# Rows of 432 elements in the gate/up buffers, and every stage's buffers 32 bytes further

## The chip, the core and the metric

The kernel runs on one core of one Trainium2 chip. The metric is the device time in microseconds (us) of one execution. Five engines work side by side: PE (TensorE, the matmuls; PEld is its loading of weights), DVE (VectorE), ACT (ScalarE), POOL (GpSimd) and SP (SyncE, which here only issues transfers). They read and write SBUF, 128 partitions with an address of their own each, and PSUM, into which the matmuls accumulate. A byte address below is an address within a partition.

## What is computed

One layer of an encoder over 2064 + 528 tokens (two requests, each with 16 learned tokens ahead), width 1024, then a last RMSNorm. In float32:

```python
u = rmsnorm(h, norm1_g); z = u @ w_in              # 1024 -> 1792
mix = [conv(z), pool(z), fourier(z)], each RMS-normalised
h = h + (mix * mix_g) @ w_out                      # 1024 -> 1024
v = rmsnorm(h, norm2_g); gu = v @ w_gate_up        # 1024 -> 5632
gate, up = gu[..., :2816], gu[..., 2816:]
y = rmsnorm(h + (silu(gate) * up) @ w_down, final_g)
```

## The kernel before

**Stages.** They run one after the other: `project` (input projection with convolution and pooling), `fourier`, `outproj` (output projection, second norm), and `swiglu`, which holds the gate/up stage and the down stage. Every float32 operand is split into a high and a low part, and `split_product` (L79 to L83) makes three matmuls of each product: L81 takes the high weights and the high moving operand, L82 the high weights and the low moving operand, L83 the low weights and the high moving operand. So each matmul of the kernel reads 128 x 128 weights and one moving row of N elements in each partition. In a row of the trace the moving operand or the weights may stand first; here is which is which:

| stage | weights (128 columns of a row) | moving row, N elements |
|---|---|---|
| projection | w_in_hi, w_in_lo | u_hi, u_lo, 512 |
| Fourier | xf_folded_hi, xf_folded_lo | table_hi, table_lo, 344 |
| output projection | v_hi, v_lo | w_panel_hi, w_panel_lo, 512 |
| gate/up | gu_hi, gu_lo | v_form_hi, v_form_lo, 428 or 424 |
| down | act_hi, act_lo | gu_hi, gu_lo, 512 |

**Gate/up and down.** Both use a scheme of seven products of half-size blocks ("forms") in place of eight. The gate/up stage goes three times over 1280 token columns in all, 428, 428 and 424 of them at a time (`HALVES`). Within a time, for each of 11 pairs of output blocks, seven forms and two sides y (gate and up), it runs one unit: four k-blocks, three matmuls each, so 12 matmuls into one PSUM bank (L1985 to L1995). That makes 3 x 11 x 14 = 462 units, 5544 matmuls. Between the units VectorE and ScalarE read the banks, make silu and the products, and split the next weights. The down stage runs 2310 matmuls of 512 columns (L2010 to L2013), whose weights are the activation forms act_hi and act_lo, and whose moving rows are gu_hi and gu_lo, the ring of eight slots that held the weights before.

**Buffers.** SBUF buffers stand one behind the other in each partition in the order of their allocation, each start rounded up to 32 bytes; what a stage allocates is free again after it. `build` (L2016) first allocates four small buffers for the whole kernel, the last of which is mix_tails (17120, 192 bytes). The stages' own buffers begin at byte 17312. In `swiglu` HM (L1482) is the row length of everything that holds token columns: s1, u2, u3, silu, act_left and act_right [128, 2, HM], act_sums [128, 3, HM], v_raw [128, 5, 4, HM] and the two form buffers v_form_hi and v_form_lo [128, 7, 4, HM]: seven forms of four rows k. With HM = 428 a row is 1712 bytes. The loops use the first n = 428 or 424 elements of a row. v_raw and the form buffers are freed after gate/up, and the buffers of the down stage (h_even, act_raw, y_junk, act_hi, y_tiles, act_lo) lie over them; three fillers, "gap_after_...", whose sizes follow from HM (L1521 to L1529), put act_raw at the start of v_form_hi and act_lo at the start of v_form_lo.

Starts of the matmuls' operands, in bytes:

| buffer | start | modulo 64 | modulo 512 |
|---|---|---|---|
| gu_raw, gu_hi, gu_lo | 17312, 33696, 50080 | 32, 32, 32 | 416, 416, 416 |
| v_form_hi, v_form_lo | 126496, 174432 | 32, 32 | 32, 352 |
| act_hi, act_lo | 147040, 174432 | 32, 32 | 96, 352 |
| w_in_hi, w_in_lo (projection) | 17312, 74656 | 32, 32 | 416, 416 |
| u_hi, u_lo (projection) | 132000, 148384 | 32, 32 | 416, 416 |
| w_panel_hi, w_panel_lo | 33696, 50080 | 32, 32 | 416, 416 |
| v_hi, v_lo (output projection) | 66464, 82848 | 32, 32 | 416, 416 |
| table_hi, table_lo (Fourier), rows of 1376 bytes | 182304, 190560 | 32, 32 | 32, 96 |
| xf_folded_hi, xf_folded_lo | 121824, 146400 | 32, 32 | 480, 480 |

The functions with the lines that the change touches:

Of the kernel before, what the change touches and what calls it, by code (L numbers as in the profile page):

```python
# [25 lines left out]
F32 = mybir.dt.float32  # L26
F32R = mybir.dt.float32r

P = 128
# [33 lines left out]
HALVES = (428, 428, 424)  # L63
# [5 lines left out]
UNIT_RING = 8  # L69
# [1404 lines left out]
def swiglu(nc, c, gu, dn, half, eps):  # L1474
# [4 lines left out]

    HM, SLOTS, AHEAD = max(HALVES), UNIT_RING, 6  # L1482
    ITER, UNITS = GU_ITER, FORMS * HF
    ALL = UNITS * len(PAIRS)
    A11, A21, A22, A12, AX = range(5)
# [530 lines left out]
def build(nc, c):  # L2016
    with ExitStack() as ctx:
        ident = ctx.enter_context(nc.sbuf_tensor("ident_sb", [P, P], F32))
        half = ctx.enter_context(nc.sbuf_tensor("minus_half_sb", [P, 12], F32))
        eps = ctx.enter_context(nc.sbuf_tensor("eps_sb", [P, 1], F32))  # L2020

        tail = ctx.enter_context(nc.sbuf_tensor("mix_tails_sb", [P, 6, HALO], F32))
        tail_stored = ctx.enter_context(nc.semaphore("tail_stored"))
        gu = Forms(nc, ctx, "gate_up_sums", c["w_gu_q"], c["gu_sums"], 4)
        dn = Forms(nc, ctx, "down_sums", c["w_down_q"], c["down_sums"], 2)
        project(nc, c, gu, ident, half, eps, tail, tail_stored)
        with ExitStack() as early:
            feed = Feed(nc, early, c)
            fourier(nc, c, feed, tail_stored)
            outproj(nc, c, feed, ident, half, eps)  # L2030
        swiglu(nc, c, gu, dn, half, eps)
# [88 lines left out]
```

## Time and profile before

| | |
|---|---|
| median of 3 runs | 2538.41 us (2533.21 to 2539.73) |
| profiled execution | 2538.45 us |
| its span, from the first to the last instruction | 2536.9 us |
| granted TensorE clock, mean, as a share of full speed | 0.973 |

The profile is one execution, recorded by the hardware. "Busy" is the time in which an engine has at least one instruction under way. Matmuls are pipelined: the next one starts while the one before still drains, so the duration given for a matmul (some 0.35 us) is longer than the time from its start to the next start (some 0.19 us). How long a row of matmuls takes is read from starts, in the timeline. PEclk is the granted clock as a share of 2.4 GHz: 1.00 is 2.4 GHz, 0.50 is 1.2 GHz.

### The profile page before, as it was taken

What the parts mean: (1) busy time and instruction counts of PE and PEld (TensorE: products, weight loads), DVE (VectorE), ACT (ScalarE), POOL (GpSimd) and SP (SyncE); (2) the same over time, 40 slices, a digit from 0 to 9 for tenths busy, and PEclk for the clock granted to TensorE, in tenths of its full rate; (3) what the DMA queues carried; (4) which work ended last, traced back from release to release, by engine and by line L of the source; (5) the groups of instructions that cost most, each with busy time, mean ns of one, the idle gap of its engine ahead of it and who ended that gap; (6) DMA issues with size and microseconds to landing.
All of it is one profiled execution on the core that took longest, in us unless ns stands there. A gap on an engine that the chain in (4) does not pass through costs nothing. (4 is left out here: it accounts for less than half of the span.)

```text
span 2536.9 us, 32588 instructions
## 1 busy us (share of the span) xinstructions
PE 2411.9 (95%) x11786; PEld 2152.6 (85%) x11786; DVE 1547.4 (61%) x2312; ACT 902.9 (36%) x1486; POOL 360.1 (14%) x509
## 2 busy tenths in 40 slices
PE   6999999788999689999999999999999999999997
PEld 4887888677888589999999999899999788888886
DVE  4444545555878475565865556855556575686775
ACT  4121211142343343333433333433333333444543
POOL 0110110006444001111011111111111000100101
PEclk9999999887999899999999999999999999999999
DMA  5656872265566456667577765555554776687874
GB/s 184 212 132 167 215 200 61 92 201 199 195 253 216 154 185 206 213 215 199 185 224 221 220 199 163 162 180 177 181 171 142 251 237 189 211 304 222 268 231 138
DMA packets 216058, 492.95 MB, mean 194 GB/s; under 512 B 27552, under 2 KB 60866, under 8 KB 207469
## 3 DMA queue, kind: packets, MB, share of 16 engines
q1 hardware_dynamic: 188301, 358.99, 43.3%
q0 software_dynamic: 27616, 132.11, 17.5%
q8 instruction: 85, 1.39, 0.2%
q14 instruction: 56, 0.46, 0.1%
HBM read 395.90 MB, written 164.31 MB: 221 GB/s over the span
## 5 line engine op out<-in xcount | busy, mean ns | idle before, releaser
L81 PE MATMUL gu_bank<-v_form_hi_sb,gu_hi_sb 128*128 128x428 f32 (+1 forms) x1848 | 663.1, 359 | 38.1 <-DVE gu_lo_sb L1811 17.1
L82 PE MATMUL gu_bank<-v_form_lo_sb,gu_hi_sb 128*128 128x428 f32 (+1 forms) x1848 | 661.0, 358 | 0.0
L83 PE MATMUL gu_bank<-v_form_hi_sb,gu_lo_sb 128*128 128x428 f32 (+1 forms) x1848 | 660.6, 357 | 0.0
L1716 ACT ACTIVATE gu_hi_sb<-gu_raw_sb 128x512 fp32r<-128x512 f32 x462 | 285.9, 628 | 360.0 <-PE gu_bank L83 360.0
L1811 DVE TENSOR_TENSOR gu_lo_sb<-gu_raw_sb,gu_hi_sb 128x512 fp32r<-128x512 f32 x462 | 311.1, 686 | 157.8 <-ACT gu_hi_sb L1716 157.8
L81 PEld LDWEIGHTS gu_bank<-v_form_hi_sb,gu_hi_sb 128*128 128x128 f32 x1848 | 349.5, 189 | 57.5 <-issue 23.3
L83 PEld LDWEIGHTS gu_bank<-v_form_hi_sb,gu_lo_sb 128*128 128x128 f32 x1848 | 349.7, 189 | 11.3
L82 PEld LDWEIGHTS gu_bank<-v_form_lo_sb,gu_hi_sb 128*128 128x128 f32 x1848 | 349.8, 189 | 11.0
L82 PE MATMUL gu_bank<-gu_lo_sb,act_hi_sb 128*128 128x512 f32 x770 | 303.4, 394 | 0.0
L81 PE MATMUL gu_bank<-gu_hi_sb,act_hi_sb 128*128 128x512 f32 x770 | 301.8, 392 | 0.0
L83 PE MATMUL gu_bank<-gu_hi_sb,act_lo_sb 128*128 128x512 f32 x770 | 298.8, 388 | 0.0
L1900 DVE TENSOR_TENSOR gu_lo_sb<-gu_raw_sb,gu_hi_sb 128x1024 fp32r<-128x1024 f32 x116 | 141.4, 1219 | 150.3 <-ACT gu_hi_sb L1752 150.3
L1752 ACT ACTIVATE gu_hi_sb<-gu_raw_sb 128x1024 fp32r<-128x1024 f32 x116 | 122.6, 1057 | 287.8 <-PE gu_bank L83 287.8
L81 PE MATMUL proj_bank<-u_hi_sb,w_in_hi_sb 128*128 128x512 f32 x480 | 188.7, 393 | 7.6 <-DVE u_lo_sb L459 6.5
L83 PE MATMUL proj_bank<-u_hi_sb,w_in_lo_sb 128*128 128x512 f32 x480 | 188.1, 392 | 0.0
L82 PE MATMUL proj_bank<-u_lo_sb,w_in_hi_sb 128*128 128x512 f32 x480 | 188.0, 392 | 0.0
L1679 POOL DMA_DIRECT2D act_forms<-act_left_sb x66 | 36.5, 552 | 998.2 <-DVE act_sums_sb L1861 998.2
L81 PEld LDWEIGHTS gu_bank<-gu_hi_sb,act_hi_sb 128*128 128x128 f32 x770 | 144.5, 188 | 33.8
L83 PEld LDWEIGHTS gu_bank<-gu_hi_sb,act_lo_sb 128*128 128x128 f32 x770 | 144.5, 188 | 32.3
L82 PEld LDWEIGHTS gu_bank<-gu_lo_sb,act_hi_sb 128*128 128x128 f32 x770 | 144.8, 188 | 28.7
L1905 DVE TENSOR_TENSOR act_lo_sb<-act_raw_sb,act_hi_sb 128x384 fp32r<-128x384 f32 (+1 forms) x231 | 132.0, 595 | 8.2 <-ACT act_hi_sb L1761 8.1
L81 PE MATMUL out_bank<-w_panel_hi_sb,v_hi_sb 128*128 128x512 f32 x320 | 129.5, 405 | 5.2 <-DVE h_sb L1347 5.2
(190 smaller groups left out, 3295.1 us busy)
## 6 DMA issues: line engine op xcount, KB each, us to landing
gu_raw_sb<-gu_sums SPq DMA_DIRECT2D x264, 256.0 KB, 3.9
gu_raw_sb<-w_gu_q SPq DMA_DIRECT2D x198, 256.0 KB, 2.7
gu_sums<-w_gu_q POOLq DMA_DIRECT2D x24, 1408.0 KB, 14.2
gu_raw_sb<-down_sums SPq DMA_DIRECT2D x132, 256.0 KB, 3.6
act_raw_sb<-act_forms SPq DMA_DIRECT2D x154, 192.0 KB, 3.7
gu_raw_sb<-w_down_q SPq DMA_DIRECT2D x99, 256.0 KB, 3.3
w_raw_sb<-w_panels SPq DMA_DIRECT2D x40, 512.0 KB, 3.5
act_raw_sb<-act_forms SPq DMA_DIRECT2D x77, 256.0 KB, 4.1
```

What stands on the lines that cost most here:

```text
L81: pe.matmul(out, w[0], x[0], start=first, stop=False, skip_group_check=True)
L82: pe.matmul(out, w[0], x[1], start=False, stop=False, skip_group_check=True)
L83: return pe.matmul(out, w[1], x[0], start=False, stop=last, skip_group_check=True)
L1679: pool.dma_start(c["act_forms"][f, m, :, at:at + n], src[:, 0:n]).then_inc(a_stored, 16)
L1716: act.activation(w_hi[:, s, :], raw[:, s, :], ACT.Copy).then_inc(w_hi_made, 1)
L1752: act.activation(w_hi[:, s:e, :], raw[:, s:e, :], ACT.Copy).then_inc(w_hi_made, 1)
L1811: dve.tensor_tensor(w_lo[:, s, :], raw[:, s, :], w_hi[:, s, :].bitcast(F32), ALU.subtract)\
L1900: dve.tensor_tensor(w_lo[:, s:e, :], raw[:, s:e, :], w_hi[:, s:e, :].bitcast(F32), ALU.subtract)\
L1905: dve.tensor_tensor(a_lo[:, s, 0:w], a_raw[:, s, 0:w], a_hi[:, s, 0:w].bitcast(F32), ALU.subtract)\
```

## The change

HM becomes the next multiple of 16 above the longest of the three column counts, 432, so a row of the gate/up buffers has 1728 bytes = 27 x 64. The last four elements of a row are neither written nor read. The fillers grow with it: gap_after_v_raw from 368 to 448 elements, gap_after_junk from 16 to 64, gap_after_y_tiles from 704 to 768. A small unused buffer of 32 bytes is allocated behind mix_tails, so all buffers of all stages start 32 bytes further, those behind the wider rows in `swiglu` further still. No instruction, wait or transfer is added or taken away.

```diff
@@ swiglu
-    HM, SLOTS, AHEAD = max(HALVES), UNIT_RING, 6
+    HM, SLOTS, AHEAD = -(-max(HALVES) // 16) * 16, UNIT_RING, 6
@@ build
         tail = ctx.enter_context(nc.sbuf_tensor("mix_tails_sb", [P, 6, HALO], F32))
+        ctx.enter_context(nc.sbuf_tensor("gap_after_tails_sb", [P, 8], F32))
         tail_stored = ctx.enter_context(nc.semaphore("tail_stored"))
```

The starts that follow from the allocation order: gu_raw, gu_hi, gu_lo 17344, 33728 and 50112 (0 modulo 64, 448 modulo 512); v_form_hi 127072 and v_form_lo 175456 (32 modulo 64); act_hi 147808 and act_lo 175456 (both 32 modulo 64 and 352 modulo 512). In the other stages every start is 32 more.

## Rows read from the trace of the kernel before

**Rows 1.** The page: its span, and part 1, busy time and share of each engine

```profile
span 2536.9 us, 32588 instructions
...
PE 2411.9 (95%) x11786; PEld 2152.6 (85%) x11786; DVE 1547.4 (61%) x2312; ACT 902.9 (36%) x1486; POOL 360.1 (14%) x509
```

**Rows 2.** Windows by stage: stretch, length, PE, PEld, DVE, ACT, POOL, PEclk, DMA, GB/s

```profile
850.00:1995.00 1145.00, 1104.77 (x5640) 1060.26 (x5639) 705.39 (x1106) 430.08 (x714) 137.31 (x248) 0.98 0.61 194
1995.00:2525.00 530.00, 526.92 (x2303) 431.99 (x2301) 358.32 (x501) 238.49 (x374) 34.76 (x64) 1.00 0.71 228
```

**Rows 3.** Waits, 910 to 1980: waiter, releaser: total us, times, longest

```profile
PE gu_bank L81 <- DVE u_sb L1877: 6.9, 3, 2.7
```

**Rows 4.** Lines by form: tile, shape, count, busy us, mean ns, idle before

```profile
L81 PE MATMUL gu_bank<-v_form_hi_sb,gu_hi_sb 128*128 128x428 f32 x1232 | 442.9, 360 | 32.1 <-DVE gu_lo_sb L1811 17.1 <-DVE u_sb L1877 6.9 <-ACT s_sb L1735 5.1
...
L82 PE MATMUL gu_bank<-gu_lo_sb,act_hi_sb 128*128 128x512 f32 x770 | 303.4, 394 | 0.0
L81 PE MATMUL gu_bank<-gu_hi_sb,act_hi_sb 128*128 128x512 f32 x770 | 301.8, 392 | 0.0
L83 PE MATMUL gu_bank<-gu_hi_sb,act_lo_sb 128*128 128x512 f32 x770 | 298.8, 388 | 0.0
...
L81 PE MATMUL gu_bank<-v_form_hi_sb,gu_hi_sb 128*128 128x424 f32 x616 | 220.2, 357 | 6.0 <-DVE u_sb L1877 6.0
```

**Rows 5.** Windows of the stretches counted, and one at the lower clock

```profile
145.60:210.60 65.00, 65.00 (x288) 53.83 (x287) 28.14 (x45) 8.94 (x16) 13.21 (x16) 1.00 0.79 182
...
546.56:555.80 9.24, 9.24 (x60) 9.14 (x59) 3.86 (x5) 3.30 (x5) 1.07 (x2) 1.00 0.75 222
...
817.14:847.00 29.86, 29.86 (x133) 24.72 (x132) 19.20 (x23) 4.24 (x4) 3.18 (x1) 1.00 0.06 19
...
930.13:962.70 32.57, 32.57 (x169) 31.33 (x169) 19.04 (x33) 11.53 (x20) 3.87 (x7) 1.00 0.55 188
...
1257.30:1260.50 3.20, 3.20 (x11) 2.96 (x10) 3.13 (x5) 0.25 (x2) 0.00 (x0) 0.50 0.09 22
...
1722.66:1755.06 32.40, 32.40 (x169) 31.37 (x169) 18.97 (x33) 11.51 (x20) 3.74 (x7) 1.00 0.58 177
```

**Rows 6.** Timeline of PE, projection, Fourier, output projection: start us, us, instruction

```profile
145.61 0.40 PE L82 MATMUL proj_bank<-u_lo_sb,w_in_hi_sb 128*128 128x512 f32 x1
...
210.45 0.39 PE L83 MATMUL proj_bank<-u_hi_sb,w_in_lo_sb 128*128 128x512 f32 x1
...
546.56 0.32 PE L82 MATMUL dft_bank<-table_lo_sb,xf_folded_hi_sb 128*128 128x344 f32 x1
...
555.67 0.32 PE L83 MATMUL dft_bank<-table_hi_sb,xf_folded_lo_sb 128*128 128x344 f32 x1
...
817.14 0.40 PE L81 MATMUL out_bank<-w_panel_hi_sb,v_hi_sb 128*128 128x512 f32 x1
...
846.85 0.39 PE L83 MATMUL out_bank<-w_panel_hi_sb,v_lo_sb 128*128 128x512 f32 x1
```

**Rows 7.** Timeline of PE, gate/up and down at the full clock

```profile
930.13 0.36 PE L82 MATMUL gu_bank<-v_form_lo_sb,gu_hi_sb 128*128 128x428 f32 x1
...
962.54 0.40 PE L81 MATMUL gu_bank<-v_form_hi_sb,gu_hi_sb 128*128 128x428 f32 x1
...
1722.67 0.35 PE L82 MATMUL gu_bank<-v_form_lo_sb,gu_hi_sb 128*128 128x424 f32 x1
...
1754.90 0.39 PE L81 MATMUL gu_bank<-v_form_hi_sb,gu_hi_sb 128*128 128x424 f32 x1
...
1993.02 0.39 PE L81 MATMUL gu_bank<-gu_hi_sb,act_hi_sb 128*128 128x512 f32 x1
...
2521.53 0.39 PE L83 MATMUL gu_bank<-gu_hi_sb,act_lo_sb 128*128 128x512 f32 x1
```

**Rows 8.** Timeline of PE in gate/up at the lower clock

```profile
1257.55 0.56 PE L83 MATMUL gu_bank<-v_form_hi_sb,gu_lo_sb 128*128 128x428 f32 x1
...
1260.04 0.56 PE L81 MATMUL gu_bank<-v_form_hi_sb,gu_hi_sb 128*128 128x428 f32 x1
```

## The prediction

> **What bounds the kernel.** I read the page first: 2536.9 us of span, with TensorE busy for 95% of it [rows 1]. The sums by stage follow [rows 2]: the gate/up stage and the down stage fill 1675 of the 2537 us, and in the down stage TensorE is busy for all but 3 us. The waits of the gate/up stage say how much of it TensorE stands still: 6.9 us in three waits for VectorE, the one kind of wait that the view gives for it there [rows 3]. So in these two stages the time is the number of matmuls times the time from one start to the next, and nothing else ends later. The counts are 3 x 1232 matmuls of 428 columns, 3 x 616 of 424 and 3 x 770 of 512 [rows 4]. The durations in that view overlap their successors, so they are no rate; the rate comes from starts.
>
> **The rate of each stage.** Each stretch used here has the full granted clock, 2.4 GHz [rows 2, 5], and no wait inside it; the count is that of rows 5 less the one matmul already in flight at its start.
> - Projection, 512 columns: 287 starts, so 286 steps, from 145.61 to 210.45: 226.7 ns [rows 6].
> - Output projection, 512: 131 steps in 29.71 us: 226.8 ns [rows 6].
> - Fourier, 344: 58 steps in 9.11 us: 157.1 ns [rows 6].
> - Gate/up, 428: 167 steps in 32.41 us: 194.1 ns [rows 7].
> - Gate/up, 424: 167 steps in 32.23 us: 193.0 ns [rows 7].
> - Down, 512: 2309 steps from 1993.02 to 2521.53: 228.9 ns [rows 7].
>
> At 2.4 columns per ns these are 544.1, 544.3, 377.0, 465.8, 463.2 and 549.4 column times. Take the columns off: 32.1, 32.3 and 33.0 are left in the first three, 37.8, 39.2 and 37.4 in the last three. So a matmul with weights of its own costs its columns and 32 more, and **gate/up and down pay another 5 to 7 columns each**. At the lower clock, 1.2 GHz (granted 0.50 for a few us after TensorE had waited 2.7 us for VectorE [rows 3, 5]), gate/up takes 2.49 us for 7 steps, 355.7 ns or 427 columns [rows 8]: there both disappear. Something that delivers operands at a fixed pace is late at the full clock only. All that the change can touch on TensorE is this excess: 3696 x 5.8/2.4 ns = 8.9 us, 1848 x 7.2/2.4 = 5.5 us, 2310 x 5.4/2.4 = 5.2 us, together 19.6 us of 2538.
>
> **Where the operands lie.** The three clean stages have every row at a multiple of 32 bytes, and within one stage the hi and lo weights start at the same place modulo 512 bytes (projection 416 and 416, output projection 416 and 416, Fourier 480 and 480). The others break one of the two. In gate/up a form's row is 1712 bytes, so rows k = 0, 1, 2, 3 of the moving operand start at 32, 16, 0 and 48 modulo 64: half of them lie across a 32-byte boundary. In down all rows are at 32 modulo 64, but the weights act_hi start at 96 and act_lo at 352 modulo 512. Its three lines differ, though their shapes are equal: 392, 394 and 388 ns [rows 4].
>
> **What the change does to that.** It adds and removes no instruction, wait or transfer; every loop still runs over n = 428 or 424 elements, so the sole price is in addresses.
> 1. Rows of 1728 bytes = 27 x 64. All rows of one form buffer now start alike modulo 64. With the shift and the larger small buffers v_form_hi moves from byte 126496 to 127072 and v_form_lo from 174432 to 175456: every row of both is at 32 modulo 64, none at 16 or 48.
> 2. The 32 bytes. gu_raw, gu_hi, gu_lo (and w_in, u, w_panel, v) go from 32 to 0 modulo 64. All buffers of the projection, the Fourier stage and the output projection move together, so the distances between moving and weight rows stay; I cost these stages at nothing. What hides an error here is nothing: PE is the bound there too, and the nearest row with a misfit, down, shows 5.4 columns, so the cost could be 1440 + 960 matmuls (5 blocks of 12 and of 8 panels, 24 each) x 2.2 ns = 5 us; a gain there is bounded by the 32 columns, taken up under the rivals.
> 3. In down, act_hi moves from 147040 to 147808 and act_lo from 174432 to 175456: both are now at 352 modulo 512, alike as in the clean stages. The moving rows gu_hi and gu_lo go to 448.
>
> Working: gate/up with 424 columns, nearest row the Fourier stage, which like it has a column count that is a multiple of 8 and rows at multiples of 32 bytes: excess from 7.2 to about 1 column, 6.2/2.4 x 1848 = 4.8 us. With 428 columns the bounds are 460 (columns and 32) and 464: in down the three steps sum to 3 x 549.4 = 1648 = 103 x 16 columns, in the projection one step is 34 x 16, so steps of equal alignment may come in multiples of 16, and 464 is the next. 460 gives 8.9 us, 464 gives 1.8/2.4 x 3696 = 2.8 us; no row is nearer to either end, so I take the middle, 5.9 us. Down: from 549.4 to 544.3, the output projection's, 5.1/2.4 x 2310 = 4.9 us, or nothing if the hi/lo misfit is not its cause. Sum 4.8 + 5.9 + 4.9 = 15.6 us.
>
> Does something else become late? VectorE is busy 58% and ScalarE 35% in gate/up [rows 5], and 68% and 45% in down [rows 2]; TensorE gets 1 to 1.5% faster there, which neither notices. The engines' own accesses to the wider rows keep their element counts. The DMAs move the same bytes; their share of 0.55 to 0.71 there [rows 2, 5] rises by 1%. The tail after the last matmul, some 15 us [rows 1, 7], is unchanged.
>
> The profiled execution took 2538.45 us, 1.6 over its span, and the median of the three runs is 2538.41; so 2538.45 - 15.6 = **2522.9 us**.
>
> **Rivals.**
> - *No effect.* The excess belongs to the column counts and the order of the buffers, not to rows at 16 modulo 32. For it: down has no such rows and pays 5.4 columns all the same [rows 7]. Against: the 344-column stage is clean [rows 6]. Time 2536 to 2541. The Trainium skill (SBUF — State Buffer, Specifications (TRN2)) gives SBUF lines of 16 bytes, with a penalty for each crossing into a new one; rows of 1712 bytes already start on such a line and fill 107 of them, so by that rule this rival holds and the change gives nothing. The trace speaks half against it: the columns cost 1 per 1/2.4 ns in the clean stages whatever the line.
> - *Multiples of 16.* Uniform rows lock every step to 464 columns, for 428 and 424 alike: 2.8 us gained, 0.8/2.4 x 1848 = 0.6 us lost, and down gains 4.9 or nothing: 2531 or 2536. For it: the multiples of 16 above. Against: the Fourier stage steps by 377, which is none.
> - *Slower: the new pairing collides.* Now moving rows and weights agree modulo 64 in projection, output projection and down (32 and 32). Afterwards gate/up has moving rows at 32 and weights at 0, down the reverse. If such a pair makes every matmul wait as the dearest of down's three lines does (394 ns against a mean of 391.3 [rows 4], so 549.4 + 6.5, an excess of 12), the prices are 6.2 x 3696, 4.8 x 1848 and 6.6 x 2310 columns: 9.5 + 3.7 + 6.4 = 19.6 us, 2558. It decides once gate/up's step is above 194.5 ns. For it: in gate/up's old rows k = 0 and k = 2 mixed both pairings and the stage was not clean; against: in the Fourier stage rows alternate between 32 and 0 against weights at 32, and it is clean.
> - *The 32 columns shrink too.* No row has such weights at 0 modulo 64, so they might come in faster: half of the 32 columns on the 7854 matmuls of gate/up and down and the 2400 of the projections is 10,254 x 16/2.4 ns = 68 us, so 2455 to 2470. Against: the gap is the same 32 or 33 at 344 and at 512 columns. The Trainium skill (TensorE: Matmul & The Clock Gate, Step-by-step: what each phase is for) has weights come through a read port of their own that takes nothing from the running matmul; by it neither the weights' address nor this rival would matter, and the 32 columns that each step shows speak against the rule as it stands.
>
> **How the numbers follow.** The forecast has 45%, with an own range of 2519 (428 columns at 460) to 2528 (down unchanged). No effect 20%, multiples of 16 17%, slower 13%, shrinking gap 5%. The range 2515 to 2545 leaves out the last, and most of the slower case. About 0.3% (7.6 us) is what a measurement of this kernel can tell from no change. Faster by more: 45 + 5 + 7 of the multiples (those at 2531 or under) = 57%. Within: 20 + 10 = 30%. Slower: 13%.
>
> **What would show it.** The steps from start to start: 424 columns near 190.3 ns, 428 between 191.7 and 193.3, down 226.8 with its three lines equal; projection and output projection still 226.7, Fourier 157. A 428 step of 193.3 with 424 at 193.3 is the second rival, above 194.5 the third. The forecast is wrong if gate/up keeps 194 and 193, which means that 32-byte boundaries aren't what costs the columns; step 3 is wrong alone if down keeps 228.9.

## The result, and the profile after

The changed kernel takes 2549.07 us (median of 16 runs, 2540.26 to 2555.83) against 2537.90 for the kernel before (16 runs, 2533.21 to 2547.39). The ratio is 1.0039, with a 95% interval from 1.0029 to 1.0050: slower by 0.4%, where 2522.9 was forecast. The profiled execution took 2551.33 us, 12.9 more than that of before.

The page of the changed kernel, its span and the busy time of each engine, to be read against [rows 1]:

```profile
span 2549.7 us, 32588 instructions
...
PE 2425.7 (95%) x11786; PEld 2154.6 (85%) x11786; DVE 1547.7 (61%) x2312; ACT 902.4 (35%) x1486; POOL 359.8 (14%) x509
```

The number of instructions is the same, and every engine but TensorE is busy for as long as before. TensorE's matmuls are busy 13.8 us longer. The lines of the down stage by form, to be read against [rows 4] (after the shape: count, busy us, mean ns of one, idle time before):

```profile
L83 PE MATMUL gu_bank<-gu_hi_sb,act_lo_sb 128*128 128x512 f32 x770 | 307.2, 399 | 0.0
L82 PE MATMUL gu_bank<-gu_lo_sb,act_hi_sb 128*128 128x512 f32 x770 | 303.4, 394 | 0.0
L81 PE MATMUL gu_bank<-gu_hi_sb,act_hi_sb 128*128 128x512 f32 x770 | 301.8, 392 | 0.0
```

L81 and L82 kept their 392 and 394 ns; L83 went from 388 to 399. What that makes in steps from start to start is in the timeline of PE: first and last matmul of down, and the stretches of gate/up that stand in [rows 7]:

```profile
931.90 0.36 PE L82 MATMUL gu_bank<-v_form_lo_sb,gu_hi_sb 128*128 128x428 f32 x1
...
964.28 0.39 PE L81 MATMUL gu_bank<-v_form_hi_sb,gu_hi_sb 128*128 128x428 f32 x1
...
1725.63 0.35 PE L82 MATMUL gu_bank<-v_form_lo_sb,gu_hi_sb 128*128 128x424 f32 x1
...
1757.90 0.39 PE L81 MATMUL gu_bank<-v_form_hi_sb,gu_hi_sb 128*128 128x424 f32 x1
...
1995.66 0.40 PE L81 MATMUL gu_bank<-gu_hi_sb,act_hi_sb 128*128 128x512 f32 x1
...
2534.42 0.40 PE L83 MATMUL gu_bank<-gu_hi_sb,act_lo_sb 128*128 128x512 f32 x1
```

Down: 2309 steps in 538.76 us are 233.33 ns, or 560.0 columns at 2.4 GHz, against 228.89 ns before. The 16 columns over "columns plus 32" (I call this the **excess** from here on) are exact. That is 538.76 - 528.51 = 10.25 us, most of the loss. The clock has no part in it; the windows view of the stage gives 1.00:

```profile
1996.00:2534.00 538.00, 538.00 (x2308) 432.81 (x2307) 357.90 (x500) 237.90 (x372) 34.35 (x61) 1.00 0.70 226
```

Gate/up: in the two stretches 167 steps take 32.38 and 32.27 us, 193.9 and 193.2 ns, where 194.1 and 193.0 were read before. Over all starts of the stage (some 3590 steps of 428 columns and 1815 of 424 at the full clock and without a wait) the mean excess went from 5.9 to 7.0 columns with 428 and from 7.3 to 7.7 with 424: 1.6 + 0.4 = 2.0 us lost. Together with down that is 12.2 of the 12.9 us. The projections and the Fourier stage kept theirs, some 1 column or less before and after.

### The profile page after: what moved, and what is told of

It is laid out like the page before. It is cut to its first block and busy times, and to the rows that moved or that the text cites. A ratio compares the mean times of both kernels' runs of the same rounds, so it can differ in the third digit from the quotient of the medians.

```text
span 2549.7 us, 32588 instructions
## 1 busy us (share of the span) xinstructions
PE 2425.7 (95%) x11786; PEld 2154.6 (85%) x11786; DVE 1547.7 (61%) x2312; ACT 902.4 (35%) x1486; POOL 359.8 (14%) x509
## 5 line engine op out<-in xcount | busy, mean ns | idle before, releaser
L81 PE MATMUL gu_bank<-v_form_hi_sb,gu_hi_sb 128*128 128x428 f32 (+1 forms) x1848 | 663.8, 359 | 36.1 <-DVE gu_lo_sb L1811 16.9
L82 PE MATMUL gu_bank<-v_form_lo_sb,gu_hi_sb 128*128 128x428 f32 (+1 forms) x1848 | 662.5, 359 | 0.0
L83 PE MATMUL gu_bank<-v_form_hi_sb,gu_lo_sb 128*128 128x428 f32 (+1 forms) x1848 | 660.9, 358 | 0.0
L81 PEld LDWEIGHTS gu_bank<-v_form_hi_sb,gu_hi_sb 128*128 128x128 f32 x1848 | 349.8, 189 | 56.1 <-issue 21.7
L83 PEld LDWEIGHTS gu_bank<-v_form_hi_sb,gu_lo_sb 128*128 128x128 f32 x1848 | 349.8, 189 | 12.3
L82 PEld LDWEIGHTS gu_bank<-v_form_lo_sb,gu_hi_sb 128*128 128x128 f32 x1848 | 350.0, 189 | 10.8
L83 PE MATMUL gu_bank<-gu_hi_sb,act_lo_sb 128*128 128x512 f32 x770 | 307.2, 399 | 0.0
L82 PE MATMUL gu_bank<-gu_lo_sb,act_hi_sb 128*128 128x512 f32 x770 | 303.4, 394 | 0.0
L81 PE MATMUL gu_bank<-gu_hi_sb,act_hi_sb 128*128 128x512 f32 x770 | 301.8, 392 | 0.0
L81 PE MATMUL proj_bank<-u_hi_sb,w_in_hi_sb 128*128 128x512 f32 x480 | 188.8, 393 | 7.7 <-DVE u_lo_sb L459 6.6
L82 PE MATMUL proj_bank<-u_lo_sb,w_in_hi_sb 128*128 128x512 f32 x480 | 188.1, 392 | 0.0
L83 PE MATMUL proj_bank<-u_hi_sb,w_in_lo_sb 128*128 128x512 f32 x480 | 187.9, 391 | 0.0
L82 PEld LDWEIGHTS gu_bank<-gu_lo_sb,act_hi_sb 128*128 128x128 f32 x770 | 144.5, 188 | 37.7
L81 PEld LDWEIGHTS gu_bank<-gu_hi_sb,act_hi_sb 128*128 128x128 f32 x770 | 144.5, 188 | 34.4
L83 PEld LDWEIGHTS gu_bank<-gu_hi_sb,act_lo_sb 128*128 128x128 f32 x770 | 144.5, 188 | 33.2
L81 PE MATMUL out_bank<-w_panel_hi_sb,v_hi_sb 128*128 128x512 f32 x320 | 130.1, 407 | 7.2 <-DVE h_sb L1347 7.2
```

Source lines behind the costliest of these rows:

```text
L81: pe.matmul(out, w[0], x[0], start=first, stop=False, skip_group_check=True)
L82: pe.matmul(out, w[0], x[1], start=False, stop=False, skip_group_check=True)
L83: return pe.matmul(out, w[1], x[0], start=False, stop=last, skip_group_check=True)
```

## The experiments

**The theory.** What differs between the clean stages and the others is not where a row starts, nor whether the hi and the lo weights start alike, but the **distance** from the start of the weights to the start of the moving row, modulo 256 bytes. It is 0 in both projections, before (all at 416 modulo 512) and after (all at 448). In down it was 64 (416 - 96 and 416 - 352, modulo 256) and became 96 (448 - 352). Its rivals: the place of the moving rows themselves (gu_hi and gu_lo went from 32 to 0 modulo 64), the pairing modulo 64 that the prediction names, and step 3 of the prediction (hi and lo weights unlike). One stage doesn't fit the theory in this form: the starts of the Fourier stage and its rows of 1376 bytes give all eight multiples of 32 as distances, and it is clean with its 344 columns.

The kernels that were executed more than once, at a glance; "excess" is in columns, in gate/up for the longer and the shorter column count. The steps of down are last start minus first start over 2309. The others (act_hi256, act32, act_mixed, sweep_down, sweep_forms) have one execution each and are read from their traces alone.

| kernel | down: distance, step (excess) | gate/up: distances | excess | median us | ratio to before, 95% interval |
|---|---|---|---|---|---|
| before | 64, 228.9 ns (5.3) | mixed, steps of 16 | 5.9 / 7.3 | 2537.90 | |
| changed | 96, 233.3 (16.0) | mixed, steps of 64 from 32 | 7.0 / 7.7 | 2549.07 | 1.0039 [1.0029, 1.0050] |
| shift32 | 64, 228.9 (5.3) | as before | 5.8 / 7.2 | 2539.21 | 1.0000 [0.9987, 1.0014] |
| rows432 | 96, 233.3 (16.0) | as changed | 7.4 / 7.9 | 2551.43 | 1.0044 [1.0028, 1.0060] |
| act_rel0 | 0, 226.7 (0.0) | as changed | 7.0 / 7.7 | 2535.97 | 0.9989 [0.9973, 1.0005] |
| act0_only | 0, 226.7 (0.0) | as before | 6.0 / 7.3 | 2532.42 | 0.9980 [0.9968, 0.9992] |
| forms448 | 0, 226.7 (0.0) | 0 | 6.5 / 4.4 | 2531.46 | 0.9976 [0.9966, 0.9987] |
| cols432 | 0, 226.7 (0.0) | 0, columns 432 / 416 | 5.9 / 2.8 | 2527.54 | 0.9960 [0.9945, 0.9975] |
| cols448 | 0, 226.7 (0.0) | 0, columns 448 / 416 | 14.6 / 3.4 | 2535.50 | 0.9991 [0.9981, 1.0000] |
| best | 0, 226.7 (0.0) | 128 / 192 | 17.3 / -7.7 | 2540.80 | 1.0013 [1.0002, 1.0025] |
| forms0_192 | 0, 226.7 (0.0) | 0 / 192 | 7.9 / -7.8 | 2525.83 | 0.9942 [0.9925, 0.9959] |
| forms96 | 0, 226.7 (0.0) | 96 / 192 | 4.8 / -7.8 | 2520.77 | 0.9923 [0.9907, 0.9939] |

**shift32: the 32 bytes alone.** The unused buffer of the change, with rows of 428.

> Only the 32 bytes, rows stay at 428 elements. Theory (distance): what costs is the distance from the start of the weights to the start of the moving row, modulo 256 bytes. All distances are those of the kernel before: down 64 bytes, step 228.9 ns, gate/up 194.1 and 193.0 ns, 2538 us. Rival (place): the moving rows gu_hi and gu_lo at 0 in place of 32 modulo 64 make down slow: step 233.3 ns, 2548 us.

The timeline of PE in this kernel, first and last matmul of down:

```profile
1997.07 0.39 PE L81 MATMUL gu_bank<-gu_hi_sb,act_hi_sb 128*128 128x512 f32 x1
...
2525.58 0.39 PE L83 MATMUL gu_bank<-gu_hi_sb,act_lo_sb 128*128 128x512 f32 x1
```

528.51 us, to the hundredth that of before. All operands of all stages have moved by 32 bytes together, gu_hi and gu_lo to 0 modulo 64 among them, and no stage shows it. The place of the moving rows by itself is out.

**rows432: the rows alone.** HM rounded up to 432, without the unused buffer.

> Only the rows of 432, no 32 bytes. In down the moving rows stay at 416 modulo 512 and the weights go to 320, so the distance is 96 bytes, as in the changed kernel. Theory (distance): down 233.3 ns, gate/up as in the changed kernel, 194.5 and 193.3 ns, 2549 us. Rival (place): gu_hi and gu_lo lie as before, so down keeps 228.9 ns, and only gate/up's 2 us are added: 2540 us.

The same two rows of the timeline of this kernel:

```profile
1997.09 0.39 PE L81 MATMUL gu_bank<-gu_hi_sb,act_hi_sb 128*128 128x512 f32 x1
...
2535.86 0.40 PE L83 MATMUL gu_bank<-gu_hi_sb,act_lo_sb 128*128 128x512 f32 x1
```

538.77 us, 233.33 ns: the whole loss is here, though gu_hi and gu_lo lie as before. The wider rows have moved act_hi and act_lo, which are laid over the form buffers, and with them the distance to 96.

**act_rel0: the changed kernel with down's weights 96 bytes further.** The buffers that lie between and behind them (act_raw, y_junk, y_tiles and on) move along.

```diff
         sb("gap_after_v_raw", [P, V_RAW - 2 * PAIRS[0][1] * D])
+        sb("gap_before_act", [P, 24])
```

> The changed kernel with act_raw, act_hi, act_lo and what follows 96 bytes further, so that weights and moving rows of down start alike modulo 256, as in both projections. Theory (distance): down 226.8 ns, 2310 x 6.5 ns = 15 us less than the changed kernel, 2534 us. Rival (place): gu_hi and gu_lo stay at 0 modulo 64, so 233.3 ns and 2549 us. Rival (distance modulo 64 only, the pairing that the prediction names): as in the kernel before, whose distance is 0 modulo 64 too: 228.9 ns, 2539 us.

The same two rows of the timeline of this kernel:

```profile
1993.65 0.40 PE L81 MATMUL gu_bank<-gu_hi_sb,act_hi_sb 128*128 128x512 f32 x1
...
2517.06 0.39 PE L83 MATMUL gu_bank<-gu_hi_sb,act_lo_sb 128*128 128x512 f32 x1
```

523.41 us, 226.68 ns: the step of the projections, 15.35 us less than in the changed kernel; its median lies 13 us under the changed kernel's. The pairing modulo 64 is out too: a distance of 64 (the kernel before) and of 0 (here) are the same modulo 64, and the steps differ by 5.3 columns.

**act_hi256: step 3 of the prediction by itself.** In the kernel before, act_hi (and y_tiles behind it) 256 bytes further, so that act_hi and act_lo start alike modulo 512.

```diff
-        sb("gap_after_junk", [P, FREED * 4 * HM - RING_SIZE - D])
+        sb("gap_after_junk", [P, FREED * 4 * HM - RING_SIZE - D + 64])
-        sb("gap_after_y_tiles", [P, V_FORM - FREED * 4 * HM - RING_SIZE - 2 * D])
+        sb("gap_after_y_tiles", [P, V_FORM - FREED * 4 * HM - RING_SIZE - 2 * D - 64])
```

> The kernel before with act_hi alone 256 bytes further, so that act_hi and act_lo both start at 352 modulo 512. This is step 3 of the prediction by itself: it expects down at 226.8 ns and its three lines equal. Theory (distance modulo 256): all distances stay 64 modulo 256, so 228.9 ns and the same three unequal lines.

The same two rows of the timeline of this kernel:

```profile
1997.76 0.39 PE L81 MATMUL gu_bank<-gu_hi_sb,act_hi_sb 128*128 128x512 f32 x1
...
2526.27 0.39 PE L83 MATMUL gu_bank<-gu_hi_sb,act_lo_sb 128*128 128x512 f32 x1
```

528.51 us again, and the lines by form still give 392, 394 and 388 ns (steps with an excess of 6, 12 and -2 columns). Whether the two weights start alike modulo 512 is worth nothing here, and a move by 256 bytes changes nothing, so the period can be 256.

**act32: the kernel before with down's weights 32 bytes further.** The same edit as in act_rel0, with 8 elements.

> The kernel before with the buffers of down's weights 32 bytes further: distance 32 for all of down. Theory (distance): as slot 7 of the run with eight distances, 16 columns, 233.3 ns, 10 us more than before. Rival (the nearer to 0, the cheaper; the 16 of that slot came from its neighbours): between 0 and 5.4 columns, 227 to 229 ns.

The same two rows of the timeline of this kernel:

```profile
1992.95 0.39 PE L81 MATMUL gu_bank<-gu_hi_sb,act_hi_sb 128*128 128x512 f32 x1
...
2531.72 0.40 PE L83 MATMUL gu_bank<-gu_hi_sb,act_lo_sb 128*128 128x512 f32 x1
```

538.77 us, 233.33 ns, excess 16.0. So 32 bytes from the clean place cost three times as much as 64. Nearness to 0 is no guide. The run also rules out the place of the weights by itself: act_hi and act_lo start at bytes 147072 and 174464 here and in shift32 alike, and down steps by 233.3 ns here and by 228.9 there, where the moving rows lie 32 bytes further.

**act_mixed: act_hi at 0, act_lo at 96.** act_hi starts 64 bytes further than in the kernel before, act_lo 224.

> The kernel before with act_hi at distance 0 and act_lo at distance 96 in down. Theory (distance), if the weights that are loaded while a matmul runs collide with its moving row: only the matmul of L82, during which act_lo is loaded, is dear, 16 columns or so, the other two 0, on average 5 columns, 228.9 ns. If it is a matmul's own weights that count, L83's step is the dear one. Rival (hi and lo have to start alike): all three lines dear, 233 ns or more.

The same two rows of the timeline of this kernel:

```profile
1993.28 0.40 PE L81 MATMUL gu_bank<-gu_hi_sb,act_hi_sb 128*128 128x512 f32 x1
...
2532.04 0.40 PE L83 MATMUL gu_bank<-gu_hi_sb,act_lo_sb 128*128 128x512 f32 x1
```

538.76 us, 16.0 columns on average, as if all three were at 96. By line the steps have an excess of 10, 24 and 14 columns. Here my theory failed in both of its forms: with one matmul in three at a dear distance the three together are as dear as if all were. The excess isn't a price of each matmul by itself; it looks as if the sequence settles into one **rhythm** (a pattern of steps that repeats), and here into the dear one. The rival named the result, 233 ns, but likeness of hi and lo isn't what makes a stage clean: in act32 they start alike modulo 256, and it is as dear. That unlike starts add a cost of their own is not ruled out.

**sweep_down: eight distances in one kernel.** In the kernel before, both buffers 64 bytes further, so that slot 0 is at distance 0, and their rows 32 bytes longer, so that each slot is 32 bytes off the one ahead of it.

```diff
+        sb("gap_before_act", [P, 16])
...
-        a_hi = sb("act_hi", [P, SLOTS, UNIT], F32R)
+        a_hi = sb("act_hi", [P, SLOTS, UNIT + 8], F32R)
...
-        a_lo = sb("act_lo", [P, SLOTS, UNIT], F32R)
+        a_lo = sb("act_lo", [P, SLOTS, UNIT + 8], F32R)
```

> The kernel before, with rows of 2080 in place of 2048 bytes in act_hi and act_lo, so that the eight slots of down's weights lie at distances of 0, 224, 192, ... 32 bytes (modulo 256) from the moving rows. Theory (distance modulo 256): excess over columns plus 32 of 0 columns at 0, 5.4 at 64 and 16 at 96, as in the runs so far, the other five distances between 0 and 16; the stage takes between 523.8 and 539.2 us. Rival (the rows' own start, or one common distance for all, decides): all eight slots cost the same.

Excess by slot, mean of the steps from the fourth of each unit on (some 170 steps per slot):

| distance | 0 | 32 | 64 | 96 | 128 | 160 | 192 | 224 |
|---|---|---|---|---|---|---|---|---|
| excess | 0.0 | 16.4 | 4.2 | 17.0 | 14.1 | 19.7 | 16.6 | 15.5 |

Two units in the timeline of this kernel, nine steps each; the first two rows belong to a slot at distance 0, the others to one at 96:

```profile
2017.12 0.39 PE L83 MATMUL gu_bank<-gu_hi_sb,act_lo_sb 128*128 128x512 f32 x1
...
2019.16 0.40 PE L83 MATMUL gu_bank<-gu_hi_sb,act_lo_sb 128*128 128x512 f32 x1
...
2031.04 0.39 PE L83 MATMUL gu_bank<-gu_hi_sb,act_lo_sb 128*128 128x512 f32 x1
...
2033.14 0.40 PE L83 MATMUL gu_bank<-gu_hi_sb,act_lo_sb 128*128 128x512 f32 x1
```

2.04 and 2.10 us for nine steps: 226.7 and 233.3 ns, a few us apart in one stage. 0 is the clean distance, 64 the next; the other six cost 14 to 20 columns. Within this run no buffer moves and the excess goes with the slot, so other buffers that moved in the runs above are not its cause. The kernel before had the second best of eight and the change a poor one: six of the eight places would have lost about what it lost, so where a move that doesn't look at this distance lands is a matter of luck, and the odds were for a loss. The whole stage took 535.71 us.

**act0_only: the kernel before with the one thing mended.** act buffers 64 bytes further, distance 0 in down, all else as before.

> The kernel before with the buffers of down's weights 64 bytes further and nothing else: distance 0 in down, gate/up as before. Theory (distance): down 226.8 ns, 4.9 us less: 2533 us. Rival (the 4.9 us come back elsewhere, down's transfers being nearer): 2538 us.

Measured 2532.42 us, ratio 0.9980 [0.9968, 0.9992], down at 226.7 ns. The 4.9 us that step 3 had promised can be had, by another move of the same buffers than the change made.

**forms448: distance 0 in gate/up too.** Rows of 448 elements in the two form buffers of the kernel before, and a filler of 128 bytes ahead of them. 1792 bytes = 7 x 256, so every row k of every form has the same distance.

```diff
+    ROW, PAD = 448, 32
...
+            early("gap_before_forms", [P, PAD])
-            vf_hi, vf_lo = (early(n, [P, FORMS, 4, HM], F32R) for n in ("v_form_hi", "v_form_lo"))
+            vf_hi, vf_lo = (early(n, [P, FORMS, 4, ROW], F32R) for n in ("v_form_hi", "v_form_lo"))
```

> The kernel before with rows of 448 elements (1792 bytes = 7 x 256) in the two form buffers alone and 128 bytes ahead of them: every distance in gate/up and in down is 0 modulo 256. Theory (distance): down 226.8 ns (4.9 us less), gate/up with 428 columns between 191.7 and 193.3 ns and with 424 between 190.0 and 193.3 ns (2.4 to 14.4 us less): 2519 to 2531 us. Rival (distance modulo 64 only): down keeps 228.9, gate/up 194.5 and 193.3 as in the changed kernel: 2540 us. Rival (place): 2538 us.

2531.46 us, the upper end of what the theory gave. Down is clean, gate/up isn't: 6.5 columns with 428, 4.4 with 424. Two stretches of 428 columns in the timeline of this kernel, 143 and 150 steps:

```profile
996.07 0.36 PE L83 MATMUL gu_bank<-v_form_hi_sb,gu_lo_sb 128*128 128x428 f32 x1
...
1023.71 0.36 PE L82 MATMUL gu_bank<-v_form_lo_sb,gu_hi_sb 128*128 128x428 f32 x1
...
1301.24 0.36 PE L82 MATMUL gu_bank<-v_form_lo_sb,gu_hi_sb 128*128 128x428 f32 x1
...
1330.64 0.36 PE L82 MATMUL gu_bank<-v_form_lo_sb,gu_hi_sb 128*128 128x428 f32 x1
```

The first takes 193.3 ns a step, 464 columns = 29 x 16, excess 4.0; the second 196.0 ns, excess 10.4. Same lines, same addresses, same clock. In each the pattern of steps repeats unchanged, for up to hundreds of steps. It changes only late in a turn (the 14 units of one pair of output blocks), where a unit mostly begins with a single longer step, or at a wait; that the longer step causes the change is not shown. With 424 columns the two rhythms have an excess of 0 and of 8. So gate/up at distance 0 has two stable rhythms with 428 columns, and two with 424.

**cols432 and cols448: other column counts at distance 0.** The 1280 columns cut into 432, 432, 416 and into 448, 416, 416 (HALVES, SEQ_AT and TOKEN_AT accordingly), form rows of 448. To make room, cols448 also frees mix_tails before `swiglu` and lays three small buffers elsewhere; all distances stay 0.

> The kernel with form rows of 448 elements and all distances 0, and the 1280 token columns cut into 432, 432 and 416 in place of 428, 428 and 424. Theory (distance, and steps that lock at multiples of 16 columns): 432 + 32 = 29 x 16 and 416 + 32 = 28 x 16, so no excess in any start phase: 193.3 and 186.7 ns, gate/up 14.5 us and down 4.9 us less than before, 2519 us. Rival (gate/up's rest of 4 to 6 columns has nothing to do with the column count): 196.0 and 188.5 ns, 2532 us.

Measured 2527.54 us, between the two: 416 columns have an excess of 0 or 4 in most units, mean 2.8, but 432 keep 5.9 (3 to 9 from unit to unit). A multiple of 16 in "columns plus 32" is not the condition.

> All distances 0, form rows of 448 elements, and the token columns cut into 448, 416 and 416. The projections and down are clean at 512 columns, and 512 + 32 = 17 x 32; the third of 416 columns in the run with 432 came down to an excess of 0 to 4 columns, the thirds of 432 (432 + 32 = 14.5 x 32) kept 6. Theory (distance 0, and columns plus 32 a multiple of 32): 448 + 32 = 15 x 32 and 416 + 32 = 14 x 32, steps of 200.0 and 186.7 ns, at most 4 columns more for 416: gate/up 8 to 14.5 us and down 4.9 us less than before, 2518 to 2525 us. Rival (gate/up has an excess of its own whatever the columns and distances): 6 columns on average, gate/up as before, 2533 us.

Measured 2535.50 us; this theory fell as well. A stretch of 448 columns, 143 steps:

```profile
1060.69 0.37 PE L83 MATMUL gu_bank<-v_form_hi_sb,gu_lo_sb 128*128 128x448 f32 x1
...
1090.24 0.37 PE L82 MATMUL gu_bank<-v_form_lo_sb,gu_hi_sb 128*128 128x448 f32 x1
```

206.6 ns are 496 columns, an excess of 16 at distance 0. What is clean with 512 columns in down is dear with 448 in gate/up: the good distance seems to depend on the column count (the two stages differ in other things too).

**sweep_forms: seven distances in gate/up.** As forms448, with 32 bytes more from form to form; in a turn the forms come in the order of their distances.

> Rows of 448 elements as in forms448, with 32 bytes more between the forms, so that form t of gate/up lies at distance 32 t from its weights, 0 to 192 modulo 256. Theory (distance): lowest at t = 0 (4 to 10 columns with 428, 0 to 8 with 424), as high as 16 at the distances that are dear in down (32, 96, 160, 192). Rival (in gate/up the column count alone sets the excess): all seven forms within 2 columns of each other, 6.5 with 428 and 4.4 with 424. As a by-product act_hi lies at distance 160 and act_lo at 0 in down: 16 columns if a mixture is as dear as in the run with 0 and 96.

The forms are far from alike. With 428 columns the excess is 4.0 in every turn at 32, 96 and mostly 160, about 9 at 64, and 0 (mean 0.5) at 128; with 424 it is 8 at 96 and 128, 0 at 160, and -8 at 192. Two stretches without a wait, 18 steps with 428 at 128 and 6 with 424 at 192:

```profile
1570.37 0.35 PE L83 MATMUL gu_bank<-v_form_hi_sb,gu_lo_sb 128*128 128x428 f32 x1
...
1573.82 0.35 PE L83 MATMUL gu_bank<-v_form_hi_sb,gu_lo_sb 128*128 128x428 f32 x1
...
1781.77 0.35 PE L82 MATMUL gu_bank<-v_form_lo_sb,gu_hi_sb 128*128 128x424 f32 x1
...
1782.88 0.35 PE L82 MATMUL gu_bank<-v_form_lo_sb,gu_hi_sb 128*128 128x424 f32 x1
```

The last is 1.11 us for 6 steps, 185 to 187 ns: fewer than 32 columns over the column count, so the 32 are no floor. As a by-product down, with act_hi at 160 and act_lo at 0, has 8.0 columns, not 16: a mixture isn't always as dear as its dearest distance (19.7 at 160 in sweep_down).

**best, forms0_192, forms96: choosing distances for gate/up.** The token columns are gone through in thirds, two of 428 columns and one of 424. All three kernels have down at 0 and the third of 424 columns at 192, and differ in the distance of the 428 columns, 128, 0 and 96. OFF puts the columns of a third so many elements further into the rows of 448. The edit of forms96:

```diff
+    ROW, PAD = 448, 56
+    OFF = (0, 0, 24)
...
-                                        [v[:, AT[f], k, 0:n] for v in (vf_hi, vf_lo)],
+                                        [v[:, AT[f], k, OFF[i // HF]:OFF[i // HF] + n] for v in (vf_hi, vf_lo)],
```

> Down at distance 0; form rows of 448 elements with all forms at distance 128 for the thirds of 428 columns, and the operands of the third of 424 columns 16 elements further in their rows, so at distance 192. These are the cheapest distances of the run with 32 bytes more from form to form: excess 0.4 columns with 428 at 128 and -8 with 424 at 192. Theory (distance and column count together set the excess, whatever form it is): 428 columns 191.8 ns, 424 columns 186.7 ns, down 226.8: 3696 x 2.3 + 1848 x 6.3 + 2310 x 2.1 ns = 25 us less than before, 2513 us. Rival (that run's cheap forms were cheap only because their neighbours lay otherwise): gate/up as with distance 0, some 4 to 6 columns, 2531 us.

2540.80 us: 424 columns kept their -8, but 428 at 128, the cheapest form of the sweep, settled at an excess of 20 in the whole of the first third and most of the second. 143 steps of it, 200.0 ns each:

```profile
993.34 0.36 PE L83 MATMUL gu_bank<-v_form_hi_sb,gu_lo_sb 128*128 128x428 f32 x1
...
1021.94 0.36 PE L82 MATMUL gu_bank<-v_form_lo_sb,gu_hi_sb 128*128 128x428 f32 x1
```

The name that I gave this kernel was wrong. In a part of the second third the same addresses ran at 0. So 128 has a rhythm at 0 and one at 20. That in the sweep the form before it had led into the cheap one would fit, but isn't shown.

> The same with the thirds of 428 columns at distance 0, as in the run with all distances 0, and the third of 424 at 192. Theory: 428 columns as in that run, 6.5 columns on average, 194.4 ns, 0.9 us more than before; 424 columns 186.7 ns, 11.3 us less; down 5.0 us less: 2523 us. Rival (which state the 428 columns settle in is decided by what runs before them and can change with any shift): 4 to 10 columns, 2519 to 2529 us.

2525.83 us: 428 columns at 0 went between 4 and 10 as in forms448, 7.9 on average, 424 stayed at -8.

> Down at distance 0; all forms at distance 96 for the thirds of 428 columns and at 192 for the third of 424. In the run with 32 bytes more from form to form, the 428-column steps at 32 and 96 locked at 464 columns (4 over columns plus 32) in every turn, those at 128 and 0 did not stay at one value; the uniform 424 columns at 192 stayed at -8. Theory (distance and column count set the locked steps; distances with one locked step keep it when all forms have them): 428 columns 193.3 ns, 424 columns 186.7, down 226.8: 2.7 + 11.3 + 5.0 us less than before, 2519 us. Rival (a uniform distance can settle in a dear state that the neighbours prevented, as with 128): 428 at 12 columns or more, 200 ns, 2537 us or more.

2520.77 us, ratio 0.9923 [0.9907, 0.9939], near the 2519 expected: faster than the kernel before by 0.8% and than the changed one by 28 us. The timeline of this kernel, 143 steps with 428, 143 with 424, and all of down:

```profile
997.69 0.36 PE L83 MATMUL gu_bank<-v_form_hi_sb,gu_lo_sb 128*128 128x428 f32 x1
...
1025.34 0.36 PE L82 MATMUL gu_bank<-v_form_lo_sb,gu_hi_sb 128*128 128x428 f32 x1
...
1723.12 0.35 PE L81 MATMUL gu_bank<-v_form_hi_sb,gu_hi_sb 128*128 128x424 f32 x1
...
1749.82 0.35 PE L83 MATMUL gu_bank<-v_form_hi_sb,gu_lo_sb 128*128 128x424 f32 x1
...
1983.97 0.39 PE L81 MATMUL gu_bank<-gu_hi_sb,act_hi_sb 128*128 128x512 f32 x1
...
2507.38 0.39 PE L83 MATMUL gu_bank<-gu_hi_sb,act_lo_sb 128*128 128x512 f32 x1
```

193.3 ns (464 columns), 186.7 ns (448) and 226.7 ns (544). The 428 columns hold their 4 columns nearly throughout (mean 4.8). Most of the gain is that of the 424 columns, from 7.3 to -7.8: some 11.6 us. The waits of TensorE for VectorE's u_sb hardly grew. In the kernel before (first row) and in this one (total us, times, longest):

```profile
PE gu_bank L81 <- DVE u_sb L1877: 12.9, 4, 6.0
...
PE gu_bank L81 <- DVE u_sb L1881: 13.8, 5, 6.0
```

## Why the prediction was wrong

**What held.** The bound, the rates and the excess of each stage before the change. Addresses alone moved the time, and nothing else became late. There was also something to gain, 18 us in forms96.

**What held in part.** The 19.6 us of excess were taken for all that addresses can move. They bound neither side: the excess of down rose to 16 columns, and the 424 columns gained 11.6 us in forms96 where the prediction saw 5.5 to be had, since the 32 columns are no floor. Multiples of 16 columns, as the second rival had it, were measured for 544, 560, 464, 448, 496 and 480; but 470, 460 and 456 (424 columns at distance 0) are none, though all distances of their forms are alike. [rows 3] doesn't show all of the stage's waits: its window, 910 to 1980, leaves out its start and the wait of 6.0 us that [rows 4] has with 424 columns. The changed kernel has that wait too (6.0 us), so it has no part in the error.

**Step 3, down, minus 4.9 us: wrong in sign, 10.25 us lost.** This is the step that failed most. The prediction compared the hi weights with the lo weights and found them unlike modulo 512; act_hi256 shows that this costs nothing. The quantity that counts in down stood in the same table, one row further: weights against the moving row, modulo 256. It was 0, 0 in the clean projections and 64 in down, and the change made it 96. The first step also treated a clean row as a property of the row, a multiple of 32 bytes; but the same 512 columns at a multiple of 32 bytes cost 0, 5.3 or 16 columns by the distance alone.

**Steps 1 and 2, gate/up, minus 10.7 us: 2.0 us lost.** Rows of 1728 bytes did bring every row to 32 modulo 64, and that was worth nothing: 193.9 and 193.2 ns are the sign by which the prediction itself said it would be wrong. 1728 is 192 modulo 256, so the distances still change from row to row, now in steps of 64 from 32 in place of steps of 16. rows432 shows that the loss comes with the rows; why this set costs 7.0 columns stays open, since three of its four distances (32, 96 and 160) cost some 4 each with 428 columns in sweep_forms, and 224 was not tried there. The middle between 460 and 464 columns was an average of two guesses; the stage stayed at 467 columns a step with 428 and 464 with 424. Even all distances at 0 would have given 1 us there, not 10.7 (forms448: excess 6.5 and 4.4, so 0.9 us lost and 2.1 gained).

**The rivals.** The third named the mechanism, moving rows against weights, and the side; it had the period wrong (64), so it read the kernel before as well paired and expected gate/up to lose more than down. Its 12 columns became 16 in down and 7.0 and 7.7 in gate/up. Its own sign, a gate/up step above 194.5 ns, is met by the mean over the stage alone (467.0 columns, 194.6 ns), not by the stretch (193.9). It was given 13%, though the rows of before held a reason for more: the row length moved weights and moving rows of down against each other by 32 bytes, and no clean stage had any distance but 0 with 512 columns. Its counterexample, the Fourier stage, stands: with 344 columns that stage is clean though its distances run through all eight. The range ended at 2545 since most of this rival was left out of it; the time came out 4 us above.

**The two rules that the prediction weighed.** By the rule on SBUF lines in the Trainium skill (SBUF — State Buffer, Specifications (TRN2)) rows of 1712 and of 1728 bytes are alike, and nothing would change; the runs disagree, 233.3 against 228.9 ns a step of down in rows432, though every start in down is a multiple of 32 bytes before and after. By the rule of two separate read ports in the Trainium skill (TensorE: Matmul & The Clock Gate, Step-by-step: what each phase is for) loading weights takes no read bandwidth from the running matmul, so the address of the weights should not slow it; with the moving rows left in place, moving the weights' buffers (and those of down that lie about them) changed the step between 226.7 (act0_only), 228.9 (before) and 233.3 ns (act32), and so did the slot alone in sweep_down. So as they stand they don't cover this case.

**What stays open.** Why 256 bytes, why 64 is cheaper than 32, why the good distance is another from one column count to the next (0 with 512 columns, 192 with 424, with 448 not 0, while a mixture of all eight is clean with the 344 of the Fourier stage), and which of its rhythms a stage settles in. A collision between the reading of weights and of moving rows would explain that their distance counts, but no run shows the reading itself. The gain of forms96 was found by a sweep, not by a rule.

## What to carry to other kernels

Where TensorE is the bound and every matmul has weights of its own, read the step from start to start for each stage and subtract the columns: stages with equal shapes can be expected to agree, and where they don't, compare the start of the weights with the start of the moving row modulo 256 bytes. A change to a buffer's size moves everything that is laid behind or over it; list the distances of all matmuls before and after, not only those of the rows that were resized. The price of a distance is best measured with a row length that sweeps it within one kernel, and the chosen one then tried with all rows alike, since what is cheap among other distances can be dear alone, as 128 was here.

## What the hardware showed that I had not expected

- The step of one and the same 512-column matmul at the full clock is 226.7, 233.3, 228.9 and 233.3 ns as the distance from the weights to the moving row grows by 32 bytes at a time (0, 32, 64, 96).
- One matmul in three at a dear distance can cost as much as all three (act_mixed, 16.0 columns with 0 and 96); two in three at 160 cost 8.0 (sweep_forms).
- The same addresses hold two rhythms: with 428 columns 464 or 470 a step at distance 0, 460 or 480 at distance 128.
- Less than 32 columns over the column count is possible: 424 columns at distance 192 run in 448, in nearly all of the last third of three kernels.
